# Joint FFN and paged decode stage: the two halves of a K unit are transposed at two neighbouring decode places, and their loads are issued there

## The chip, the cores and the metric

The kernel runs on one core of a Trainium2 chip. The metric is device time in microseconds, as the median of the runs shown; lower is better. TensorE (PE; its weight loads are PEld), VectorE (DVE), ScalarE (ACT), GpSimd (POOL) and SyncE (SP, which here only issues DMAs) work on lists of instructions of their own and meet at semaphores.

## What is computed

One step of a decoder layer in float32, for a prompt of 2048 tokens and for eight sequences of eight new tokens each, whose past of 8192 tokens lies in a paged cache (pages of 128 tokens, 8 heads x 64).

```python
p = x @ w_in                                  # q | k | v | forget gates | pooling channels
att = softmax(q.k / sqrt(d) + c[t] - c[s]) @ v    # c: running sum of log sigmoid of the gates
x1 = LayerNorm(alpha * x + concat(att, pool) @ w_out)
h  = conv3(x1 @ w_up + b_up)                  # causal, depthwise, over positions
x2 = LayerNorm(alpha * x1 + (gelu(gate) * val) @ w_down)
```

The change lies where two parts of this run side by side: the feed-forward part (the last two lines) of the prompt, and the attention of the eight decoding sequences over their cached K and V pages.

## The kernel before

The program is a row of stages: projection, gates and pooling, preparation of the decode, prompt attention, output mix of the prompt, then the **joint stage** (`stage_ffn_decode`), then the output mix and feed-forward part of the decoding tokens. Only the joint stage is touched. It spans some 2014 us, from 1461 to 3475 us of the profile.

**The feed-forward part** sets the order. The prompt goes through in 4 blocks of 512 tokens. A block is 176 weight halves `q`: 88 of the up projection (an *up stretch*), then 88 of the down projection, in two sweeps of 44 (a *down stretch*). A weight half is a [128, 512] half of a [128, 1024] chunk of w_up or w_down. float32 products are made of three passes: ScalarE rounds a half to its high part (`high`, L1779), VectorE makes the low part (`low`, L1883), TensorE multiplies hi x hi, lo x hi, hi x lo (L1640 to L1642). An up half has 12 matmuls of 512 columns on TensorE, a down half 6. `high` and `low` of half q + 3 stand in iteration q of ScalarE's and VectorE's lists. Every fourth up half finishes a pair of gate and value chunks, which goes through ScalarE (copy from PSUM L1803, first tap L1807, gelu L1812) and VectorE (two taps, L1902 and L1904, and the gate product L1913, which stands in the iterations of halves at 0 mod 4). The weight chunks pass through three buffers `raw`; SP issues the load of the chunk three ahead (`load_w`, L1551) once the low parts of the chunk that leaves are made.

**The decode part** is cut into steps, and each step gets a slot behind a weight half. `decode_steps` gives the steps, `has_slot` the slots: 7 of 8 halves in an up stretch; in a down stretch every second half, three times out of four. All five engines walk through the same loop over q and add their part of the step at that q. K and V of a sequence s come in 16 units u of four pages; n = 16 s + u counts the units. For s from 1 to 7 the steps of a unit are three in a row:

- **T**: TensorE turns the probabilities of the unit of the sequence before (`turn_p`), VectorE copies them (`copy_pt`, L1943).
- **E**: ScalarE computes the next exponentials (L1827). VectorE and TensorE have nothing of the decode part here.
- **QV**: TensorE computes the logits QK of unit n (`qk`, L1691 and L1696, right behind the weight half of its slot) and the product with V for the sequence before (`times_v`, L1707). ScalarE copies the logits (L1820). VectorE transposes K for unit n + 1 (`turn_k`, L1937) and takes maxima (`top_of`, L1966).

For s = 0 the steps are Q and R, and K is transposed at R. Between sequences stand steps X.

K arrives with tokens on partitions and has to be transposed in 32 x 32 blocks into `kt` before QK. A unit's K is two **halves** of two pages (2 x 256 KB) each. `kin` has KR = 3 buffers for halves; `kt` holds both halves of one unit. `turn_k(n)` transposes halves 2n and 2n + 1, one after the other, each after its load (`k_in`) and after QK of unit n - 1 (`s_done`), and signals `k_turned` after each. QK of unit n waits for `k_turned` at 2n + 2. On SP, `load_k(half)` (L1572) waits until the half that held the buffer is transposed; at T of unit n both halves 2n + 3 and 2n + 4 are issued. `load_w` calls stand behind them in the same list, so a wait of `load_k` holds up weight loads too. V pages are issued by GpSimd at T (L2074).

```python
def qk(s, u):
    n = UN * s + u
    pe.wait_ge(k_turned, 2 * n + 2)
    if n:
        pe.wait_ge(s_copied, n)
```

Of the kernel before, what the change touches and what calls it, by code (L numbers as in the profile page):

```python
# [1425 lines left out]
def stage_ffn_decode(nc, io, sc, persist):  # L1426
    N, TPB, ST, RAW, UN, PARTS = TB, TB // P, 2, 3, NPG // 4, NPG // 4 + 1
    KR = 3
# [5 lines left out]
    NK = NB * UN  # L1434

    def where(q):
        b, i = q // HB, q % HB
        if i < UPH:
            return b, i, i // 4, i // 2 % 2, i % 2
        return b, i, (i - UPH) // 2, None, i % 2  # L1440

    def is_up(q):
        return q % HB < UPH
# [26 lines left out]
    def part(s, u):  # L1470
        return PARTS * s + 1 + u

    with ExitStack() as ctx:
# [17 lines left out]
        kin = m.sb("kin", [P, KR, 2, AW])  # L1491
        kt = m.sb("kt", [P, 16, P])
# [24 lines left out]
        k_in = [m.sem(f"k_in{i}") for i in range(KR)]  # L1517
# [3 lines left out]
        k_turned, s_done, s_copied, exp_done = m.sem("k_turned"), m.sem("s_done"), m.sem("s_copied"), m.sem("exp_done")  # L1521
# [22 lines left out]
        def _(sp):  # L1544
            def load_w(unit):
                b, i = unit // UNITS, unit % UNITS
                if unit >= RAW:
                    sp.wait_ge(lo_done, 2 * (unit - RAW) + 2)
                src = io["w_up_t"][i // 2, :, i % 2, :, :].rearrange("p c k -> p (c k)") if i < 2 * FC else \
                    io["w_down"][0, (i - 2 * FC) % FC * P:((i - 2 * FC) % FC + 1) * P, :]  # L1550
                sp.dma_start(raw[:, unit % RAW, :], src).then_inc(raw_in[unit % RAW], 16)  # L1551
# [13 lines left out]
            def load_k(half):  # L1565
                s, first = half // (2 * UN), 2 * half
                _, pages = nc.values_load_multi_w_load_instructions(
                    ids[0:1, first:first + 2], engines=(mybir.EngineType.SP,), min_val=0, max_val=NPOOL - 1)
                if half >= KR:
                    sp.wait_ge(k_turned, half - KR + 1)  # L1570
                for j in range(2):
                    sp.dma_start(kin[:, half % KR, j, :], io["cache_k"][ds(pages[j], 1), :, :].rearrange("a t c -> (a t) c"))\  # L1572
                        .then_inc(k_in[half % KR], 16)
# [34 lines left out]
            for q in range(NQ):  # L1608
                b, i, f, gv, hf = where(q)
                if hf == 1 and q // 2 + RAW < NQ // 2:  # L1610
                    load_w(q // 2 + RAW)
                if not is_up(q) and hf == 0:
                    if f == X_LOAD_AT and b + 1 < BLOCKS:
                        load_x(b + 1)
                    if f % FC == R_LOAD_AT:
                        load_r(sweep_of(q))
                if q in step_at:
                    kind, s, u = step_at[q]
                    n = UN * s + u
                    if kind in ("Q", "QV"):  # L1620
                        if u % 2 == 1 and n // 2 + 2 < NK // 2:
                            load_bias(n // 2 + 2)
                        if u == UN - 1 and s + 1 < NB:
                            load_q(s + 1)
                    if kind in ("Q", "T"):
                        turned = n if kind == "Q" else UN * (s + 1) + u
                        for half in (2 * turned + 3, 2 * turned + 4):
                            if half < 2 * NK:
                                load_k(half)
                    if kind == "X" and u == 4 and s + 1 < NB:  # L1630
                        load_vnew(s + 1)
            sp.wait_ge(tails, FC * BLOCKS)
# [245 lines left out]
        def _(dve):  # L1878
# [50 lines left out]
            def scale_row(G, k):  # L1929
                norm.scale_row(dve, norm_links, r[:, k, :], ST * G + k, k)  # L1930

            def turn_k(n):
                for half in (2 * n, 2 * n + 1):
                    dve.wait_ge(k_in[half % KR], 32 * (half // KR + 1))
                    if n:
                        dve.wait_ge(s_done, n)
                    nc.vector.transpose(kt[:, :, half % 2 * 64:(half % 2 + 1) * 64].rearrange("p f (j t) -> p j f t", j=2),  # L1937
                                        kin[:, half % KR, :, :].rearrange("p j (f t) -> p j f t", t=32)).then_inc(k_turned, 1)

            def copy_pt(s, u):  # L1940
                dve.wait_ge(t_done, part(s, u) + 1)
                dve.wait_ge(pv_done, part(s, u))
                nc.vector.tensor_copy(pt[:, :, :, :].rearrange("p s b (h q) -> p s h b q", h=4),  # L1943
                                      ps_t[:, 0:2 * P].rearrange("p (s h b q) -> p s h b q", s=2, h=4, b=4)).then_inc(t_copied, 1)
# [71 lines left out]
            for c in range(0, DC, 2):  # L2016
                rest_of_x(0, c)
            turn_k(0)
            for q in range(NQ):
                b, i, f, gv, hf = where(q)  # L2020
                if q + 3 < NQ:
                    low(q + 3)
                if i in (UPH - 4, UPH - 2):
                    rest_of_g(SWEEPS * FC * b + (i - UPH + 4) // 2)
                if is_up(q) and hf == 0 and (f or gv):
                    conv(b, f if gv else f - 1, 1 - gv)
                    if gv == 0:
                        gate(b, f - 1)
                if not is_up(q):
                    if i == UPH:  # L2030
                        conv(b, FC - 1, 1)
                        gate(b, FC - 1)
                    if hf == 0 and f + 2 < SWEEPS * FC:
                        rest_of_g(SWEEPS * FC * b + f + 2)
                    if hf == 0 and f in X_SPLIT_AT and b + 1 < BLOCKS:
                        rest_of_x(b + 1, 2 * X_SPLIT_AT.index(f))
                    if sweep_end(q):
                        residual(q)
                for k in range(ST):
                    if lag(q, 1 + k):  # L2040
                        measure(sweep_of(q - 1 - k), k)
                    if lag(q, 2 + k):
                        scale_row(sweep_of(q - 2 - k), k)
                if q in step_at:
                    kind, s, u = step_at[q]
                    if kind == "T":
                        copy_pt(s, u)
                    if kind in ("R", "QV"):
                        if u < UN - 1:
                            turn_k(UN * s + u + 1)  # L2050
                        top_of(s, u)
                        if u == UN - 1:
                            ends(s)
                            if s + 1 < NB:
                                turn_k(UN * s + u + 1)
                    if kind == "V" and u == UN - 1:
                        ends(NB)
                    if kind == "X":
                        between(s, u)
# [331 lines left out]
```

## Time and profile before

| | |
|---|---|
| median of 3 runs | 3781.32 us (3780.01 to 3785.74) |
| the profiled execution, device time | 3789.14 us |
| its span in the profile | 3787.5 us |
| busy: PE, PEld | 3275.1 us (86%), 2624.7 us (69%) |
| busy: DVE, ACT, POOL | 2038.9 us (54%), 1705.2 us (45%), 530.3 us (14%) |
| mean granted TensorE clock | 0.928 |
| mean DMA rate | 181 GB/s |

The span covers first to last instruction; the device time includes what lies around it. The shares are means over stages with different limits, so they don't say what bounds the joint stage; for that, stretches and single places have to be read. In a timeline row stand the start in us, the duration, engine and line, and in brackets the engine's idle time just before, with what ended it.

### The profile page before, as it was taken

The page shows a single profiled execution, that of the slowest core. Times are in us where ns is not written, and L with a number is a line of the kernel's source. Part 1 is how long each engine was busy: PE and PEld are TensorE (multiplying, and loading weights), DVE is VectorE, ACT ScalarE, POOL GpSimd, SP SyncE. Part 2 cuts the span into 40 slices and gives each one's busy share as a digit, 9 for nine tenths or more (in the row PEclk, how much of TensorE's full clock was granted, in tenths as well). Part 3 has the DMA queues.
Part 4 walks back from the last instruction along what each step waited for, and adds up shares of the span by engine and source line. Part 5 has one row for each costly group of instructions (what it writes and reads, how often), then busy time and mean ns, then how long its engine had stood idle before and what let it go on. Part 6 is the DMA issues. An engine that isn't in the chain of part 4 may idle for free. (4 is left out here: it accounts for less than half of the span.)

```text
span 3787.5 us, 59667 instructions
## 1 busy us (share of the span) xinstructions
PE 3275.1 (86%) x20516; PEld 2624.7 (69%) x20516; DVE 2038.9 (54%) x3621; ACT 1705.2 (45%) x3435; POOL 530.3 (14%) x758
## 2 busy tenths in 40 slices
PE   6999933788888995999899999899998999996596
PEld 5999911567776884777667777677776777765493
DVE  2111156576766444656677665766666766565121
ACT  2111110566665212466546675456664566653130
POOL 0000000000000440011022111221112211122010
PEclk9999966899999997999999999999999999998558
DMA  4333343522211446567876677776767767574444
GB/s 146 112 110 110 109 126 128 124 57 67 69 46 48 154 144 213 180 213 245 271 285 241 218 251 258 272 264 225 245 229 260 272 241 248 190 248 178 137 156 151
DMA packets 318919, 685.44 MB, mean 181 GB/s; under 512 B 42839, under 2 KB 134903, under 8 KB 309631
## 3 DMA queue, kind: packets, MB, share of 16 engines
q1 hardware_dynamic: 268983, 519.48, 41.7%
q0 software_dynamic: 43840, 144.74, 11.0%
q10 hardware_dynamic: 5808, 17.57, 1.2%
q8 instruction: 159, 2.61, 0.3%
q14 instruction: 129, 1.06, 0.1%
HBM read 601.85 MB, written 80.44 MB: 180 GB/s over the span
## 5 line engine op out<-in xcount | busy, mean ns | idle before, releaser
L1883 DVE TENSOR_TENSOR F_w_lo<-F_raw,F_w_hi 128x512 fp32r<-128x512 f32 x704 | 497.6, 711 | 636.1 <-ACT F_w_hi L1779 635.1
L1779 ACT CAST F_w_hi<-F_raw 128x512 fp32r<-128x512 f32 x704 | 428.9, 614 | 446.0 <-DMA F_raw<-w_down 155.4
L1640 PE MATMUL F_ps_u<-F_x_hi,F_w_hi 128*128 128x512 f32 x1408 | 573.2, 407 | 28.5 <-DVE F_x_lo L1889 28.5
L1641 PE MATMUL F_ps_u<-F_x_lo,F_w_hi 128*128 128x512 f32 x1408 | 553.0, 393 | 0.0
L1642 PE MATMUL F_ps_u<-F_x_hi,F_w_lo 128*128 128x512 f32 x1408 | 552.3, 392 | 0.0
L2074 POOL DMA_DIRECT2D F_vin<-cache_v x512 | 280.6, 548 | 1489.6 <-PE F_ps_d L1707 1418.4
L1640 PEld LDWEIGHTS F_ps_u<-F_x_hi,F_w_hi 128*128 128x128 f32 x1408 | 266.5, 189 | 119.3 <-issue 54.1
L1640 PE MATMUL F_ps_y<-F_w_hi,F_g_hi 128*128 128x512 f32 x704 | 295.8, 420 | 56.3 <-DVE F_w_lo L1883 50.7
L1937 DVE STREAM_TRANSPOSE F_kt<-F_kin 128x1024 f32<-128x1024 f32 x256 | 303.7, 1223 | 40.0 <-PE F_ps_t L1696 23.9
L1642 PEld LDWEIGHTS F_ps_u<-F_x_hi,F_w_lo 128*128 128x128 f32 x1408 | 266.3, 189 | 57.8
L1641 PEld LDWEIGHTS F_ps_u<-F_x_lo,F_w_hi 128*128 128x128 f32 x1408 | 266.7, 189 | 48.7
L1641 PE MATMUL F_ps_y<-F_w_lo,F_g_hi 128*128 128x512 f32 x704 | 283.5, 403 | 0.0
L1642 PE MATMUL F_ps_y<-F_w_hi,F_g_lo 128*128 128x512 f32 x704 | 283.3, 402 | 0.0
L740 DVE TENSOR_TENSOR C_p_lo<-C_ps_t,C_p_hi 128x512 fp32r<-128x512 f32 (+1 forms) x320 | 192.8, 609 | 139.1 <-ACT C_p_hi L786 136.1
L214 PE MATMUL A_ps_p<-A_w_hi,A_x_hi 128*128 128x412 f32 (+1 forms) x680 | 243.6, 358 | 25.8 <-DVE A_w_lo L326 25.8
L777 ACT ACTIVATE C_row<-C_row,C_least 128x1024 f32<-128x1024 f32 (+2 forms) x192 | 173.0, 901 | 171.1 <-DVE C_row L728 139.0
L216 PE MATMUL A_ps_p<-A_w_hi,A_x_lo 128*128 128x412 f32 (+1 forms) x680 | 240.0, 353 | 0.0
L215 PE MATMUL A_ps_p<-A_w_lo,A_x_hi 128*128 128x412 f32 (+1 forms) x680 | 240.0, 353 | 0.0
L786 ACT CAST C_p_hi<-C_ps_t 128x512 fp32r<-128x512 f32 (+1 forms) x320 | 163.4, 517 | 137.4 <-PE C_ps_t L675 136.0
L1803 ACT ACTIVATE F_h<-F_ps_u,F_coef 128x512 f32<-128x512 f32 x176 | 120.7, 686 | 220.2 <-PE F_ps_u L1642 220.2
L675 PE MATMUL C_ps_t<-all_ident,C_row 128*128 128x128 f32 x1088 | 180.6, 283 | 43.4 <-ACT C_row L777 42.4
L1640 PEld LDWEIGHTS F_ps_y<-F_w_hi,F_g_hi 128*128 128x128 f32 x704 | 135.4, 192 | 116.4 <-DVE F_w_lo L1883 77.5
(283 smaller groups left out, 5982.5 us busy)
## 6 DMA issues: line engine op xcount, KB each, us to landing
F_kin<-cache_k SPq DMA_DIRECT2D x512, 256.0 KB, 4.3
F_vin<-cache_v POOLq DMA_DIRECT2D x512, 256.0 KB, 4.6
F_raw<-w_up_t SPq DMA_DIRECT2D x176, 512.0 KB, 6.4
F_raw<-w_down SPq DMA_DIRECT2D x176, 512.0 KB, 5.7
Fs_wu<-w_up_t SPq DMA_DIRECT2D x22, 1024.0 KB, 4.7
sc_qk<-A_qk SPq DMA_DIRECT2D x16, 1024.0 KB, 5.7
Fs_wd<-w_down SPq DMA_DIRECT2D x22, 512.0 KB, 3.3
A_prow<-w_in SPq DMA_DIRECT2D x8, 1028.0 KB, 4.9
```

The source lines that it names most:

```text
L214: nc.tensor.matmul(out, x_hi[:, t % 2, c, :], w_hi[:, c, cols], start=c == 0, stop=False)
L215: nc.tensor.matmul(out, x_hi[:, t % 2, c, :], w_lo[:, c, cols], start=False, stop=False)
L216: last = nc.tensor.matmul(out, x_lo[:, t % 2, c, :], w_hi[:, c, cols], start=False, stop=c == DC - 1)
L675: last = nc.tensor.transpose(ps_t[:, tk % 3, r * P:(r + 1) * P], row[:, n % 2, r, k * P:(k + 1) * P], ident[:, :])
L740: nc.vector.tensor_tensor(p_lo[:, i % PBUF, o:512], ps_t[:, tick_of[i] % 3, o:512], p_hi[:, i % PBUF, o:512].bitcast(F32), ALU.subtract).t ...
L1640: nc.tensor.matmul(out, a_hi, b_hi, start=first, stop=False)
L1641: nc.tensor.matmul(out, a_hi, b_lo, start=False, stop=False)
L1642: return nc.tensor.matmul(out, a_lo, b_hi, start=False, stop=last)
L1779: nc.scalar.copy(w_hi[:, q % 4, :], raw[:, unit % RAW, q % 2 * 512:(q % 2 + 1) * 512]).then_inc(hi_done, 1)
L1883: nc.vector.tensor_tensor(w_lo[:, q % 4, :], raw[:, q // 2 % RAW, q % 2 * 512:(q % 2 + 1) * 512], w_hi[:, q % 4, :].bitcast(F32), ALU.subt ...
L1937: nc.vector.transpose(kt[:, :, half % 2 * 64:(half % 2 + 1) * 64].rearrange("p f (j t) -> p j f t", j=2), kin[:, half % KR, :, :].rearrang ...
L2074: pool.dma_start(vin[j:P:4, n % 2, :, :], io["cache_v"][ds(pages[j], 1), :, :].rearrange("a (b t) c -> (a t) b c", b=4))\
```

## The change

`turn_k` now takes one half. The calls are moved:

- VectorE: the first half of unit n + 1 is transposed at QV of unit n, where both were. The second half is transposed at the E step of the unit itself, one place ahead of the QV whose QK reads it. For s = 0 (and for the first unit of s = 1, at the last R) both halves stay together.
- SP: at T of unit n only half 2n + 3 is loaded; half 2n + 4 is loaded at QV of unit n, its wait being for the transpose at E. At Q nothing changes.

The number of transposes, loads and bytes is the same, and TensorE's, ScalarE's and GpSimd's lists are unchanged.

```diff
@@ SP, the loop over q
-                    if kind in ("Q", "T"):
-                        turned = n if kind == "Q" else UN * (s + 1) + u
-                        for half in (2 * turned + 3, 2 * turned + 4):
-                            if half < 2 * NK:
-                                load_k(half)
+                    if kind == "Q":
+                        load_k(2 * n + 3)
+                        load_k(2 * n + 4)
+                    if kind == "T" and 2 * (n + UN) + 3 < 2 * NK:
+                        load_k(2 * (n + UN) + 3)
+                    if kind == "QV" and 2 * n + 4 < 2 * NK:
+                        load_k(2 * n + 4)
@@ VectorE, turn_k
-            def turn_k(n):
-                for half in (2 * n, 2 * n + 1):
-                    dve.wait_ge(k_in[half % KR], 32 * (half // KR + 1))
-                    if n:
-                        dve.wait_ge(s_done, n)
-                    nc.vector.transpose(kt[:, :, half % 2 * 64:(half % 2 + 1) * 64].rearrange("p f (j t) -> p j f t", j=2),
-                                        kin[:, half % KR, :, :].rearrange("p j (f t) -> p j f t", t=32)).then_inc(k_turned, 1)
+            def turn_k(half):
+                dve.wait_ge(k_in[half % KR], 32 * (half // KR + 1))
+                if half >= 2:
+                    dve.wait_ge(s_done, half // 2)
+                nc.vector.transpose(kt[:, :, half % 2 * 64:(half % 2 + 1) * 64].rearrange("p f (j t) -> p j f t", j=2),
+                                    kin[:, half % KR, :, :].rearrange("p j (f t) -> p j f t", t=32)).then_inc(k_turned, 1)
@@ VectorE, the loop over q
+                    if kind == "E" and u + s:
+                        turn_k(2 * (UN * (s + 1) + u) + 1)
                     if kind in ("R", "QV"):
+                        following = UN * s + u + 1
                         if u < UN - 1:
-                            turn_k(UN * s + u + 1)
+                            turn_k(2 * following)
+                            if kind == "R":
+                                turn_k(2 * following + 1)
                         top_of(s, u)
                         if u == UN - 1:
                             ends(s)
                             if s + 1 < NB:
-                                turn_k(UN * s + u + 1)
+                                turn_k(2 * following)
+                                if kind == "R":
+                                    turn_k(2 * following + 1)
```

VectorE's list in an up stretch, from the T step of unit 46 to its QV step (F_w_lo is a low part, F_cv a tap, F_g the gate product, F_kt the transposed K, F_pt the copy at T, F_tops the maxima; the E step is the one with the gate product). Before:

```order
L1943 COPY F_pt<-F_ps_t 128x2x4x4x8
L1883 TENSOR_TENSOR F_w_lo<-F_raw,F_w_hi 128x512 x2
L1902 SCALAR_TENSOR_TENSOR F_cv<-F_h,F_coef,F_cv 128x512
L1904 SCALAR_TENSOR_TENSOR F_cv<-F_h,F_coef,F_cv 128x512
L1913 TENSOR_TENSOR F_g<-F_cv 128x512
L1883 TENSOR_TENSOR F_w_lo<-F_raw,F_w_hi 128x512
L1937 STREAM_TRANSPOSE F_kt<-F_kin 128x2x16x32 x2
L1966 TENSOR_REDUCE F_tops<-F_logits 128x2
```

The same place in the changed kernel:

```order
L1944 COPY F_pt<-F_ps_t 128x2x4x4x8
L1885 TENSOR_TENSOR F_w_lo<-F_raw,F_w_hi 128x512 x2
L1904 SCALAR_TENSOR_TENSOR F_cv<-F_h,F_coef,F_cv 128x512
L1906 SCALAR_TENSOR_TENSOR F_cv<-F_h,F_coef,F_cv 128x512
L1915 TENSOR_TENSOR F_g<-F_cv 128x512
L1938 STREAM_TRANSPOSE F_kt<-F_kin 128x2x16x32
L1885 TENSOR_TENSOR F_w_lo<-F_raw,F_w_hi 128x512
L1938 STREAM_TRANSPOSE F_kt<-F_kin 128x2x16x32
L1967 TENSOR_REDUCE F_tops<-F_logits 128x2
```

The transpose behind the gate product is the second K half of unit 46; the one behind the next low part is the first half of unit 47. Before, both transposes at that place were of unit 47.

SP's list in a down stretch, from the last of the first K pair of a T step to the next weight load (F_kin is a K page, F_raw a weight chunk; the rows between two pairs read page numbers). Before:

```order
L1572 DMA F_kin<-cache_k 128x512
L1567 TENSOR_LOAD F_ids
L1567 ISA x4
L1572 ISA
L1572 DMA F_kin<-cache_k 128x512
L1572 ISA
L1572 DMA F_kin<-cache_k 128x512
L1551 DMA F_raw<-w_down 128x1024 x4
```

The same place in the changed kernel:

```order
L1572 DMA F_kin<-cache_k 128x512
L1551 DMA F_raw<-w_down 128x1024 x3
L1567 TENSOR_LOAD F_ids
L1567 ISA x4
L1572 ISA
L1572 DMA F_kin<-cache_k 128x512
L1572 ISA
L1572 DMA F_kin<-cache_k 128x512
L1551 DMA F_raw<-w_down 128x1024
```

Three weight loads now stand between the first pair and the second, and the second pair stands ahead of the fourth.

## Rows read from the trace of the kernel before

**Rows 1.** Busy time by stretch: up stretch, down stretch, whole joint stage; columns as in the first row.

```profile
core 0: us, PE busy (x) PEld busy (x) DVE busy (x) ACT busy (x) POOL busy (x), PEclk, DMA share, GB/s
1965.00:2305.00 340.00, 335.36 (x2484) 261.12 (x2483) 227.22 (x346) 223.59 (x429) 65.91 (x107) 0.99 0.70 242
2305.00:2476.00 171.00, 151.01 (x1000) 113.65 (x999) 114.58 (x207) 80.48 (x185) 30.90 (x42) 0.97 0.80 274
1461.00:3475.00 2014.00, 1915.09 (x13408) 1469.45 (x13408) 1315.29 (x2108) 1160.22 (x2360) 357.09 (x550) 0.98 0.70 242
```

**Rows 2.** TensorE's waits in the down stretch 2305 to 2476: us in total, times, longest.

```profile
PE F_ps_y L1640 <- DVE F_w_lo L1883: 17.8, 10, 4.6
```

**Rows 3.** Timeline around E and QV of unit 46, up stretch, E at 0 mod 4.

```profile
2072.70 0.69 ACT L1803 ACTIVATE F_h<-F_ps_u,F_coef 128x512 f32<-128x512 f32 x1 [2.01 <-PE F_ps_u L1642]
...
2076.86 0.69 DVE L1883 TENSOR_TENSOR F_w_lo<-F_raw,F_w_hi 128x512 fp32r<-128x512 f32 x1 [5.15 <-ACT F_w_hi L1779]
...
2079.09 0.69 DVE L1913 TENSOR_TENSOR F_g<-F_cv 128x512 f32<-128x512 f32 x1
...
2080.30 1.24 DVE L1937 STREAM_TRANSPOSE F_kt<-F_kin 128x1024 f32<-128x1024 f32 x1
...
2077.94 0.38 PE L1691 MATMUL F_ps_t<-F_wT,F_sel 128*128 128x128 f32 x2
```

**Rows 4.** Timeline, first and last of the 21 such places: gate product, QK.

```profile
1678.69 0.69 DVE L1913 TENSOR_TENSOR F_g<-F_cv 128x512 f32<-128x512 f32 x1
...
1677.76 0.38 PE L1691 MATMUL F_ps_t<-F_wT,F_sel 128*128 128x128 f32 x2
...
3210.61 0.69 DVE L1913 TENSOR_TENSOR F_g<-F_cv 128x512 f32<-128x512 f32 x1
...
3209.46 0.38 PE L1691 MATMUL F_ps_t<-F_wT,F_sel 128*128 128x128 f32 x2
```

**Rows 5.** Timeline, E at 1 mod 8 in an up stretch.

```profile
2170.42 0.68 DVE L1883 TENSOR_TENSOR F_w_lo<-F_raw,F_w_hi 128x512 fp32r<-128x512 f32 x1
...
2171.29 0.38 PE L1691 MATMUL F_ps_t<-F_wT,F_sel 128*128 128x128 f32 x2
```

**Rows 6.** Timeline, E at the fourth half of an up stretch.

```profile
2001.68 2.74 DVE L1883 TENSOR_TENSOR F_w_lo<-F_raw,F_w_hi 128x512 fp32r<-128x512 f32 x1
...
2002.02 0.46 PE L1691 MATMUL F_ps_t<-F_wT,F_sel 128*128 128x128 f32 x2 [1.06 <-DVE F_pt L1943]
```

**Rows 7.** TensorE after a stop: the stop of 2.62 us, then windows behind two stops.

```profile
1506.20 0.72 PE L1691 MATMUL F_ps_t<-F_wT,F_sel 128*128 128x128 f32 x2 [2.62 <-DVE F_kt L1937]
...
1506.40:1509.70 3.30, 3.30 (x37) 2.02 (x37) 0.74 (x2) 2.12 (x4) 0.00 (x0) 0.50 0.91 273
1572.00:1575.40 3.40, 3.40 (x42) 2.52 (x43) 1.20 (x3) 0.89 (x2) 0.00 (x0) 1.00 0.07 17
```

**Rows 8.** Timeline around E and QV of unit 67, down stretch.

```profile
2386.11 2.95 SPq L1572 DMA_DIRECT2D F_kin<-cache_k  x4
...
2387.28 0.68 DVE L1883 TENSOR_TENSOR F_w_lo<-F_raw,F_w_hi 128x512 fp32r<-128x512 f32 x1
...
2389.10 3.76 SPq L1551 DMA_DIRECT2D F_raw<-w_down  x3
...
2395.37 0.62 ACT L1779 CAST F_w_hi<-F_raw 128x512 fp32r<-128x512 f32 x1 [4.72 <-DMA F_raw<-w_down]
...
2396.02 0.69 DVE L1883 TENSOR_TENSOR F_w_lo<-F_raw,F_w_hi 128x512 fp32r<-128x512 f32 x1 [3.18 <-ACT F_w_hi L1779]
...
2395.12 0.38 PE L1691 MATMUL F_ps_t<-F_wT,F_sel 128*128 128x128 f32 x2
```

**Rows 9.** Weight loads of the down stretch 1801 to 1965, issue to landing.

```profile
DMA to landing us min/median/max: 3.1/6.3/9.5
```

**Rows 10.** Timeline around E and QV of unit 64, down stretch, with x loads.

```profile
2348.78 0.69 DVE L1883 TENSOR_TENSOR F_w_lo<-F_raw,F_w_hi 128x512 fp32r<-128x512 f32 x1 [10.42 <-ACT F_w_hi L1779]
...
2342.07 0.38 PE L1691 MATMUL F_ps_t<-F_wT,F_sel 128*128 128x128 f32 x2
...
2349.53 0.80 PE L1640 MATMUL F_ps_y<-F_w_hi,F_g_hi 128*128 128x512 f32 x1 [4.64 <-DVE F_w_lo L1883]
```

More of the change, by code:

```diff
@@ L2018, in _ @@
             turn_k(0)
+            turn_k(1)
             for q in range(NQ):
```

## The prediction

> **What bounds the kernel.** The change touches the joint stage alone, so I first read busy time by stretch: of the 2014 us of that stage TensorE is busy for 1915, and in an up stretch for 335.4 of 340 [rows 1]. TensorE sets the pace there and has next to no reserve: whatever makes it wait is paid. Next the waits: in a down stretch it waits 17.8 us for the low parts of the weights [rows 2], and those waits lead back to loads. Last, the timeline at the places that the change touches: who is early there, VectorE with its list of the E step, or TensorE with QK.
>
> A word on names: a **place** is one decode slot, n is the K unit whose QK stands there, and "k mod 4" is the weight half's number within its block. QK of unit n needs both K halves of n. Before, both are transposed one whole unit ahead. After, the second is transposed in the E step, one place ahead of the QK that needs it. So the question is whether VectorE is through with its E step when TensorE arrives at QK.
>
> **Part 1, up stretches: the second transpose now comes just before its reader.** VectorE runs its list in order, and at E the transpose stands behind low(q+3), and where they fall there, the taps and the gate product. Take unit 46, E at 0 mod 4 [rows 3]: ScalarE gets the finished up product at 2072.70 (it waited 2.01 us for TensorE), goes through copy, table load and gelu, and rounds the next weights; VectorE's low starts at 2076.86, its gate product ends at 2079.09 + 0.69 = 2079.78; a transpose of 1.24 us would end at 2081.02. TensorE started this QK at 2077.94. It would wait 3.08 us. Nothing that the change removes stands ahead in this chain: VectorE was idle 5.15 us before that low, waiting for ScalarE, which waited for TensorE. So the wait is tied to TensorE's own time and comes back at each such place, however late TensorE already is.
>
> I did this for all 83 E places in up stretches: end of VectorE's last instruction of the step + 1.24 - start of QK.
> - E at 0 mod 4, ordinary: 21 places, 11 with about 2.84 and 10 with 3.08. First and last [rows 4]: 1678.69 + 0.69 + 1.24 - 1677.76 = 2.86; 3210.61 + 0.69 + 1.24 - 3209.46 = 3.08. Together 62.0 us; three more right after a down stretch add 1.9.
> - E at 1 mod 8: 11 places, 2170.42 + 0.68 + 1.24 - 2171.29 = 1.05 each [rows 5], 11.5 us.
> - E at the fourth half of an up stretch: 3 places, 2001.68 + 2.74 + 1.24 - 2002.02 = 3.64 [rows 6] and two like it, 10.5 us. The ten or so at 2 mod 4 that are late, mostly by under 0.2, give 6.2 us in all, a few others 0.8.
> - 29 places are early enough and cost nothing; what hides them is the weight half that TensorE still has to do.
>
> Sum 93 us. Bounds: 80, if waits of about 0.1 to 0.2 us vanish and one in ten of the rest is absorbed; 100, if the signal to TensorE adds 0.1 us at 54 places and the delayed low part adds a little.
>
> The Trainium skill (Vector Engine (DVE) Microarchitecture Reference, section 3.8) says the transposing front end sustains one element per cycle and lane; by it and the 0.96 GHz that its page "Trainium Kernel Development and Optimization" (NeuronCore Architecture) gives VectorE, 1024 elements would be an estimated 1.07 us, and this term some 9 us less. The trace has 1.24 us for the instruction, and the trace decides.
>
> **Part 2, the clock after a stop.** Stops of 2.6 to 3.2 us occur in this stage already. After one of 2.62 us TensorE's granted clock was 0.50 (1.2 GHz) for 3.3 us, after one of 2.73 us it stayed at 1.00 (2.4 GHz) [rows 7]. 3.3 us at half clock lose about 1.7. There will be 24 stops of about 3 us in up stretches (21 + 3). I take every second one: 20 us. Ends: 0, and 41 if each is followed by it.
>
> **Part 3, down stretches: the same wait, against earlier weight loads.** Taken alone it would be as bad: at unit 67 low starts at 2396.02, 2396.02 + 0.69 + 1.24 = 2397.95, and QK started at 2395.12: 2.83 us late [rows 8]. 24 of 29 such places are late, 85 us together. But here the chain is another: ScalarE had waited 4.72 us for w_down. That load was issued at 2389.10, right behind four K loads that took SP 2.95 us from 2386.11, themselves held by the two transposes, and it landed 6.3 us after its issue; the shortest landing of such a load is 3.1 us [rows 8, 9]. After the change only one transpose (1.24 us less) and two K loads (1.5 us of issue less, of which 1.1 counts, since the low part that frees the buffer ended at 2387.28 + 0.68) stand before it, 2.3 us in all, and 512 KB less is ahead of it: at the stretch's mean of 274 GB/s [rows 1] that is 1.9 us, or nothing where the load waits for V pages instead. I take 0.8, so 3.1 us earlier in all, with 2.3 and 4.2 as the ends. Then 17 places that are late by 1.9 to 3.3 cost near nothing (2 us), five late by 3.9 to 5.0 about 1.1 each (5.5), and the two that load x there are another matter: at unit 64 TensorE waited 4.64 us anyway, but after its QK; now QK waits too, until 2348.78 + 0.69 + 1.24 = 2350.71, and its 2.8 us no longer lie under the wait, so it resumes near 2353.5 instead of 2349.53: 4.0 us, less some 0.5 [rows 10], 7 for two. The second K pair now goes ahead of another weight load: 0, if TensorE has its 1.5 us of issue in hand, or 27 x 1.5 = 40; that load brings no long wait now (the waits of rows 2 are ten, 1.8 us on average), so I stay near the low end, 5 us. Term: 2 + 5.5 + 7 + 5, about 20 us. Ends: -5 (the relief also takes a tenth of three times 17.8 us) and 85 (no relief).
>
> Unchanged and free: number of transposes, loads and bytes; s = 0, where both halves stay together; SP's new wait for the second transpose, which ends before the low part that its next weight load waits for. The first half's load has three places (over 9 us) where it had five, against 6.3 us to landing for a weight load that is as large as the pair [rows 9]: covered; if not, VectorE is late at QV, where low parts are one weight half ahead.
>
> **Sum.** 93 + 20 + 20 = 133 us on the profiled execution's 3789.1: 3922. The median of the runs shown is 7.8 us below that execution: **3914 us**. A measurement of this kernel can tell about 0.2%, 7.6 us, from no change.
>
> **Rivals.**
> - *Down stretches get no relief* (0.15). Weight loads come no earlier, all 85 us are paid: 93 + 20 + 85 = 198, 3979 us. For it: the same bytes per round must come. Against: the issue itself is 2.3 us earlier, and landings of 3.1 us occur [rows 9]. The Trainium skill (DMA: Bandwidth & Descriptors, "Issuing engines are not separate DMA queues") says that transfers of all issuers interleave on the same 16 engines; by that spreading the K loads moves bytes and saves none, which is this rival. The trace of before can't settle it.
> - *Half the waits are absorbed* (0.12). After a stop ScalarE and VectorE are ahead and the next place is in time. Then 46 + 10 + 5 = 61: 3842 us. Against: the chain of rows 3 begins anew at each up product.
> - *Faster* (0.04): the transposes at E end before QK, and the earlier weight loads remain. Place: down stretches; it decides where 3.1 us of relief exceeds each lateness and the up chain is shortened by as much. Price: three down stretches with 17.8 us of waits [rows 2], half of it gone: 27 us less, 3754. It needs the gate product at 2079.78 to be 3.1 us earlier, for which nothing in the change is a reason.
> - *Nothing to be seen* (0.03): stops in up and gains in down cancel, or both transposes still stand together; but in the order they stand apart at 112 units.
>
> Forecast 0.66. Faster than by 0.2% 0.04, within it 0.03, slower 0.93. **Range** 3861 to 3985: below, 80 + 5 - 5 = 80 (3861); above, 3979 of the first rival with a little more clock; full ends together would be 100 + 41 + 85, 4007, and are left out with the absorbed case's lower part.
>
> **What would show it.** TensorE waiting for F_kt from VectorE in the QK line: some 75 waits, 110 us in all where rows of before have few; longest above 3 us, at E 0 mod 4. Up stretches near 370 us instead of 340; more stretches at clock 0.50. In down stretches w_down landings nearer 5 us, and ScalarE's longest wait for them shorter. Wrong would be: no waits at that line in up stretches, or down stretches longer by 25 us and more each.

## The result, and the profile after

The changed kernel takes 3946.95 us in the median (4 runs, 3942.76 to 3951.31). The kernel before, run beside it, takes 3783.53 us (4 runs, 3780.01 to 3791.03). The ratio is 1.0432, with a 95% interval from 1.0409 to 1.0455: slower by 163.4 us. The profiled execution has 3948.76 us of device time and a span of 3947.1 us. The forecast was 3914 us with a range up to 3985: right in sign, with a mechanism that is there, and 33 us too small. This part is above all about those 33 us.

The page's rows of the changed kernel: busy time, the granted clock in 40 slices, and the two groups that the change ties together (busy us, mean ns of one, idle time before it and its releaser).

```profile
PE 3343.6 (85%) x20516; PEld 2648.9 (67%) x20516; DVE 2062.2 (52%) x3621; ACT 1712.6 (43%) x3435; POOL 529.0 (13%) x758
...
PEclk9999966999999979999999999999998999999558
...
L1938 DVE STREAM_TRANSPOSE F_kt<-F_kin 128x1024 f32<-128x1024 f32 x256 | 316.3, 1238 | 100.0 <-PE F_ps_t L1698 84.2
...
L1693 PE MATMUL F_ps_t<-F_wT,F_sel 128*128 128x128 f32 x512 | 132.4, 344 | 139.1 <-DVE F_kt L1938 138.9
```

The instruction counts are those of before, but TensorE's are longer by 68.5 us (3275.1 before), and the matmul line with which QK begins has 139.1 us of idle time ahead of it. TensorE's waits over the span say the same (total us, times, longest):

```profile
PE F_ps_t L1693 <- DVE F_kt L1938: 138.9, 65, 7.9
...
PE F_ps_y L1642 <- DVE F_w_lo L1885: 32.3, 22, 3.1
```

The same two waits in the kernel before:

```profile
PE F_ps_y L1640 <- DVE F_w_lo L1883: 50.7, 31, 6.1
PE F_ps_t L1691 <- DVE F_kt L1937: 12.6, 11, 2.7
```

So roughly 126 us of waits came in at QK and 18 us left at the weights; smaller waits fell by some 15 us more.

Busy time by stretch, changed kernel: the four up stretches, three down stretches, and the whole joint stage (columns as in [rows 1]).

```profile
core 0: us, PE busy (x) PEld busy (x) DVE busy (x) ACT busy (x) POOL busy (x), PEclk, DMA share, GB/s
1461.00:1823.80 362.80, 336.02 (x2344) 255.16 (x2345) 215.99 (x305) 185.72 (x358) 30.65 (x56) 0.95 0.60 203
2007.70:2370.10 362.40, 333.56 (x2374) 253.80 (x2373) 219.98 (x329) 216.84 (x411) 63.57 (x102) 0.96 0.63 213
2561.90:2925.60 363.70, 333.57 (x2339) 253.21 (x2338) 220.57 (x338) 211.34 (x406) 61.37 (x98) 0.96 0.61 208
3130.70:3484.00 353.30, 327.87 (x2286) 248.60 (x2285) 214.16 (x332) 210.96 (x408) 63.57 (x102) 0.97 0.60 204
1823.80:2007.70 183.90, 166.65 (x1090) 123.75 (x1089) 125.93 (x215) 85.86 (x194) 33.41 (x46) 0.95 0.77 272
2370.10:2561.90 191.80, 168.64 (x1089) 124.65 (x1088) 123.10 (x215) 86.84 (x198) 33.06 (x46) 0.94 0.75 262
2925.60:3130.70 205.10, 171.16 (x1124) 125.79 (x1124) 123.13 (x205) 87.52 (x199) 35.25 (x50) 0.93 0.72 252
1461.00:3635.80 2174.80, 1982.62 (x13408) 1492.57 (x13408) 1338.63 (x2107) 1167.51 (x2360) 356.87 (x550) 0.95 0.65 224
```

The same four up stretches before, cut at the same instructions:

```profile
1461.50:1801.50 340.00, 322.73 (x2345) 248.45 (x2346) 214.16 (x304) 184.54 (x358) 30.65 (x56) 0.98 0.64 216
...
1982.40:2306.30 323.90, 319.26 (x2374) 248.82 (x2374) 215.95 (x327) 215.72 (x411) 63.62 (x102) 0.99 0.70 239
...
2488.70:2811.30 322.60, 318.73 (x2339) 248.32 (x2339) 216.27 (x338) 209.75 (x406) 61.41 (x98) 0.99 0.68 236
...
2998.50:3322.70 324.20, 317.27 (x2285) 245.77 (x2284) 210.77 (x331) 210.38 (x408) 63.61 (x102) 0.99 0.65 223
```

**Where the 163 us are.** The spans of the two profiled executions differ by 3947.1 - 3787.5 = 159.6 us, and all of that is in the joint stage: 2174.8 - 2014.0 [rows 1] = 161 us. A stretch's length less TensorE's busy time is its idle time, and since the instructions are the same, a growth of busy time is the price of the clock:

| | length | idle | busy |
|---|---|---|---|
| joint stage | +161 | 98.9 to 192.2: +93 | +67.5 |
| four up stretches | 1310.7 to 1442.2: +131.5 | 32.7 to 111.2: +78.5 | +53 |
| four down stretches | 703.2 to 732.5: +29 | +15 | +14 |

So 93 us are stops, and 67 us are the same work at a lower granted clock.

**One place.** The timeline of the changed kernel around QK of unit 46, the place of [rows 3]:

```profile
2115.84 0.69 DVE L1885 TENSOR_TENSOR F_w_lo<-F_raw,F_w_hi 128x512 fp32r<-128x512 f32 x1 [5.43 <-ACT F_w_hi L1781]
...
2118.07 0.69 DVE L1915 TENSOR_TENSOR F_g<-F_cv 128x512 f32<-128x512 f32 x1
2118.68 1.24 DVE L1938 STREAM_TRANSPOSE F_kt<-F_kin 128x1024 f32<-128x1024 f32 x1
2119.98 0.49 PE L1693 MATMUL F_ps_t<-F_wT,F_sel 128*128 128x128 f32 x2 [2.89 <-DVE F_kt L1938]
```

It is the chain that the prediction wrote down: VectorE idle until ScalarE's rounding, low part, taps, gate product, transpose, and only then QK. The forecast was a wait of 3.08 us, and it is 2.89 us.

**The clock after a stop.** Windows of the changed kernel behind three stops of the same kind (2.67, 2.90 and 2.89 us), the granted clock in the column ahead of the DMA share:

```profile
1681.70:1685.10 3.40, 3.40 (x37) 1.85 (x35) 1.56 (x3) 0.89 (x2) 0.00 (x0) 0.50 0.13 34
1698.80:1705.60 6.80, 6.21 (x55) 3.83 (x56) 3.63 (x6) 1.57 (x3) 0.28 (x1) 0.50 0.26 81
2119.90:2123.30 3.40, 3.32 (x54) 2.26 (x55) 1.73 (x3) 1.08 (x3) 0.00 (x0) 1.00 0.51 154
```

The clock is at its lower level (0.50, 1.2 GHz) for 3.4 us after the first and for 6.8 us around the second (it fell 0.6 us before QK began), and stays at the upper level (1.00, 2.4 GHz) after the third. By the clock's own record the up stretches spend 121.7 us at half clock, against 20.9 us before.

**A down stretch.** The same view around the E step of unit 70 (SPq rows are DMA issues). The K pair at 2505.40 is the one of QV of unit 69, the pair at 2507.96 the one of T of unit 70, the pair at 2518.97 the one of QV of unit 70:

```profile
2503.87 0.33 SPq L1580 DMA_DIRECT2D F_wT<-sc_wT  x1
2505.40 0.87 SPq L1572 DMA_DIRECT2D F_kin<-cache_k  x2
2506.32 0.43 SPq L1551 DMA_DIRECT2D F_raw<-w_down  x1
2507.96 0.85 SPq L1572 DMA_DIRECT2D F_kin<-cache_k  x2
2508.86 1.00 SPq L1551 DMA_DIRECT2D F_raw<-w_down  x2
...
2514.58 0.33 SPq L1551 DMA_DIRECT2D F_raw<-w_down  x1
2518.97 0.88 SPq L1572 DMA_DIRECT2D F_kin<-cache_k  x2
...
2516.29 0.62 ACT L1781 CAST F_w_hi<-F_raw 128x512 fp32r<-128x512 f32 x1 [2.24 <-DMA F_raw<-w_down]
2516.95 0.69 DVE L1885 TENSOR_TENSOR F_w_lo<-F_raw,F_w_hi 128x512 fp32r<-128x512 f32 x1 [2.06 <-ACT F_w_hi L1781]
2517.55 1.24 DVE L1938 STREAM_TRANSPOSE F_kt<-F_kin 128x1024 f32<-128x1024 f32 x1
2518.85 0.49 PE L1693 MATMUL F_ps_t<-F_wT,F_sel 128*128 128x128 f32 x2 [1.78 <-DVE F_kt L1938]
```

Three weight loads stand between the pairs of T and QV of one unit, 11.0 us here. But only one stands between the pair of QV and the pair of T of the next unit, and these two are issued 2.56 us apart. It is so all along the down stretches: 29 times the pair of T follows the other one by 2.55 to 6.8 us, with one weight load between them. Here the pair of QV also stands behind the load of F_wT, which waits for QK. So the weight load behind the pair of T still has both pairs a few microseconds ahead of it, much as before the change. It lands 7.4 us after its issue, and QK waits 1.78 us at a place where the forecast had next to nothing.

### The profile page after: what moved, and what is told of

Read it like the earlier page. It is cut to its first block and busy times, and to the rows that moved or that the text cites. A ratio compares the mean times of both kernels' runs of the same rounds, so it can differ in the third digit from the quotient of the medians.

```text
span 3947.1 us, 59667 instructions
## 1 busy us (share of the span) xinstructions
PE 3343.6 (85%) x20516; PEld 2648.9 (67%) x20516; DVE 2062.2 (52%) x3621; ACT 1712.6 (43%) x3435; POOL 529.0 (13%) x758
## 5 line engine op out<-in xcount | busy, mean ns | idle before, releaser
L1938 DVE STREAM_TRANSPOSE F_kt<-F_kin 128x1024 f32<-128x1024 f32 x256 | 316.3, 1238 | 100.0 <-PE F_ps_t L1698 84.2
L1693 PE MATMUL F_ps_t<-F_wT,F_sel 128*128 128x128 f32 x512 | 132.4, 344 | 139.1 <-DVE F_kt L1938 138.9
L1693 PEld LDWEIGHTS F_ps_t<-F_wT,F_sel 128*128 128x128 f32 x512 | 88.3, 207 | 204.6 <-DVE F_kt L1938 171.6
L786 ACT CAST C_p_hi<-C_ps_t 128x512 fp32r<-128x512 f32 (+1 forms) x320 | 163.4, 517 | 137.4 <-PE C_ps_t L675 136.0
```

Source lines behind the costliest of these rows:

```text
L1693: nc.tensor.matmul(out, sel[:, st, :], wT[:, n // 2 % 2, (u % 2) * P:(u % 2 + 1) * P], start=True, stop=False, skip_group_check=True)
```

## Experiments

The theory on trial: the second K half's transpose stands behind low(q+3), the taps and the gate product in VectorE's list of the E step, QK waits for it, and each stop of 2.6 us and more may be followed by half clock. The rivals: the moved loads are to blame; the down stretches pay in full; the busy time's growth has another source than the stops. "Up" and "down" below are the summed lengths of the four stretches of each kind; before they are 1310.7 and 703.2 us, in the changed kernel 1442.2 and 732.5. They come from one profiled execution of each kernel, the times from all its runs. The first four experiments ran on one chip, beside a kernel before of 3782.24 us, the other four on a second chip, beside one of 3780.37; the ratios are to the kernel before on the same chip.

### Transpose first in the E step

```diff
                 b, i, f, gv, hf = where(q)
+                if step_at.get(q, ("", 0, 0))[0] == "E" and sum(step_at[q][1:]):
+                    turn_k(2 * (UN * (step_at[q][1] + 1) + step_at[q][2]) + 1)
                 if q + 3 < NQ:
                     low(q + 3)
...
-                    if kind == "E" and u + s:
-                        turn_k(2 * (UN * (s + 1) + u) + 1)
```

> The changed kernel, with one thing moved: at E the transpose of the second K half stands ahead of everything else in VectorE's step (ahead of the low part, the taps and the gate product) instead of behind it. Theory (the loss comes from what stands ahead of the transpose in VectorE's list at E): VectorE is idle for 3 to 5 us before that low part in most up places, so the transpose is done before TensorE arrives; TensorE's waits for the transposed K fall from 138.9 us to under 25, time 3765 to 3790 us. Rival (a transpose one place ahead of its reader is late wherever it stands, or its load is late): waits of 60 us and more, over 3860 us.

Measured: 3787.94 us against 3782.24 before, 1.0017 [1.0005, 1.0029]. TensorE's waits in this kernel:

```profile
PE F_ps_y L1642 <- DVE F_w_lo L1885: 46.3, 26, 3.1
...
PE F_ps_t L1693 <- DVE F_kt L1938: 18.9, 26, 2.6
```

Its second up stretch:

```profile
1980.20:2307.20 327.00, 321.52 (x2373) 249.66 (x2372) 216.66 (x328) 216.01 (x411) 63.77 (x102) 0.99 0.69 236
```

The wait at QK falls from 138.9 to 18.9 us (26 times, longest 2.6), up is 1321.3 and down 697.4 us. The transpose is in the same place, the loads are where the change has them, and only its position in one engine's list of that step differs: that is worth 159 us. The loads can't be the cause of the slowdown. VectorE is free while it waits for ScalarE (5.43 us in the timeline above), and there the transpose costs little. It isn't free: the kernel with the moved loads alone (the third experiment) has the same loads and both transposes together, and is 16 us faster (in the profiled executions up is 13 us shorter and down 9).

### The second transpose one place earlier, at T

```diff
-                    if kind == "QV" and 2 * n + 4 < 2 * NK:
-                        load_k(2 * n + 4)
+                    if kind == "E" and 2 * (n + UN) + 4 < 2 * NK:
+                        load_k(2 * (n + UN) + 4)
...
                         copy_pt(s, u)
-                    if kind == "E" and u + s:
-                        turn_k(2 * (UN * (s + 1) + u) + 1)
+                        if s + 1 < NB and u + s:
+                            turn_k(2 * (UN * (s + 1) + u) + 1)
```

> The second K half is transposed at T, two places ahead of its QK instead of one, and its buffer's next load is issued at E instead of QV. Theory: one more weight half (2.7 us in an up stretch) exceeds nearly every lateness there (at most 2.9 us outside the starts of up stretches), so waits for the transposed K fall under 20 us and the clock comes back with them: 3765 to 3790 us. If spreading the transposes is worth something by itself, it is under 3776, below the kernel before by more than 0.2%. Rival: over 3860.

Measured: 3766.46 us, 0.9961 [0.9946, 0.9976]: faster than before. The wait at QK is 20.4 us (24 times), the one for low parts 30.8. Up is 1322.7, still 12 above before; down is 669.3, 34 below. So moving half of the K work, transpose and load, has a gain in the down stretches, once the transpose is out of QK's way. Which of the two brings it is told by the square of runs below.

### The moved loads alone, in the kernel before

```diff
-                    if kind in ("Q", "T"):
-                        turned = n if kind == "Q" else UN * (s + 1) + u
-                        for half in (2 * turned + 3, 2 * turned + 4):
-                            if half < 2 * NK:
-                                load_k(half)
+                    if kind == "Q":
+                        load_k(2 * n + 3)
+                        load_k(2 * n + 4)
+                    if kind == "T" and 2 * (n + UN) + 3 < 2 * NK:
+                        load_k(2 * (n + UN) + 3)
+                    if kind == "QV" and 2 * n + 4 < 2 * NK:
+                        load_k(2 * n + 4)
```

> The kernel before, with the moved loads alone: one K half is loaded at T and one at QV, while both transposes stay together at QV of the unit before. Theory (weight loads of the down stretches stand behind the K loads, and half of these gone helps): waits for low parts of the weights in down stretches fall from 50.7 us towards 32, time 15 to 25 us below the kernel before, 3760 to 3770. Rival (the same bytes over the same 16 engines: nothing saved): 3775 to 3791, waits for low parts as before.

Measured: 3771.82 us, 0.9967 [0.9955, 0.9979]. The loads' half of the change, alone, gains 10 us by the medians and 12 by the ratio: up 1308.6, down 688.4. The whole slowdown, and a little more, is the transposes' half. The time lies between the two ranges, and the way named by the theory carries only part of it. The waits for low parts, all of them in down stretches, fell by 4 us and not by near 19:

```profile
PE F_ps_y L1642 <- DVE F_w_lo L1885: 46.8, 27, 5.4
```

TensorE's idle time in the down stretches fell by 13 us (65.7 to 52.5), the rest of it in several small waits.

### The stops filled with work

In the changed kernel, six products of 256 columns each go ahead of QK at 21 late places in up stretches.

```diff
+            def keep_busy(count):
+                for _ in range(count):
+                    nc.tensor.matmul(ps_d[:, 2 * P:4 * P], ident[:, :], sel[:, :, :].rearrange("p a b -> p (a b)"),
+                                     start=True, stop=True, skip_group_check=True)
...
+                    if kind == "QV" and is_up(q - 1) and step_at.get(q - 1, ("",))[0] == "E" and i > 1 and (i - 1) % 4 == 0:
+                        keep_busy(6)
                     if kind in ("Q", "QV"):
                         qk(s, u)
```

> The changed kernel, with added work: at the 21 places of an up stretch where E is at 0 mod 4 (outside a stretch's first half), TensorE does six more products of 256 columns into unused PSUM columns before it waits for the transposed K. They are estimated at 2.6 us a place, what the stop there lasts, and feed nothing. Theory (a stop of 2.6 to 2.9 us costs the stop and, after it, a stretch at half clock): the stops there are filled with work, waits for the transposed K fall by some 50 us, TensorE's time at half clock in up stretches falls from 122 us by more than half, and the time falls by 25 to 40 us against the changed kernel, to 3907 to 3922. Rival (time at half clock has another cause, or costs nothing): within 8 us of 3947, or slower by what the products overrun.

One sentence on what is computed: the added products write into the bank in which the running sums of P V lie and start a new sum there, so the decoded tokens' outputs are changed, while all other instructions are the changed kernel's. Measured: 3912.40 us, 34.6 less than the changed kernel; to the kernel before the ratio is 1.0348 [1.0333, 1.0363], against 1.0432, which makes 32 us. The wait at QK, 138.9 us in the changed kernel:

```profile
PE F_ps_t L1693 <- DVE F_kt L1945: 87.2, 55, 10.3
```

The timeline of this kernel at one filled stop:

```profile
2101.60 2.75 PE L1704 MATMUL F_ps_d<-F_sel,all_ident 128*128 128x256 f32 x12
2104.65 0.38 PE L1693 MATMUL F_ps_t<-F_wT,F_sel 128*128 128x128 f32 x1 [0.30 <-DVE F_kt L1945]
```

Its four up stretches:

```profile
1456.40:1810.00 353.60, 335.66 (x2393) 258.42 (x2394) 216.32 (x305) 185.51 (x358) 30.74 (x56) 0.98 0.61 209
1996.00:2349.70 353.70, 341.46 (x2445) 263.33 (x2444) 219.66 (x329) 216.68 (x411) 63.74 (x102) 0.98 0.64 218
2542.90:2895.90 353.00, 341.08 (x2423) 263.04 (x2422) 220.52 (x338) 210.88 (x406) 61.54 (x98) 0.99 0.63 215
3097.80:3445.60 347.80, 332.26 (x2333) 254.18 (x2332) 214.20 (x332) 211.25 (x408) 63.75 (x102) 0.99 0.62 208
```

QK still starts when the transpose is done, so the stops' own length is not given back; up is 1408.1 instead of 1442.2 us, 34.1 less, although TensorE has more to do. Time at half clock in up stretches falls from 121.7 to 42.2 us, by 79.5, and half of that is 40. What was removed is only the idleness in the stops, so their price by way of the clock is shown: 32 to 35 us for 21 stops, on average 1.5 to 1.6 us, on top of the 2.6 to 2.9 us of each.

### Apart only where E lies in a down stretch

```diff
+    place_of = {step: q for q, step in step_at.items()}
+
+    def apart(n):
+        return n > UN and n < NK and not is_up(place_of["E", n // UN - 1, n % UN])
...
-                    if kind == "E" and u + s:
+                    if kind == "E" and apart(UN * (s + 1) + u):
                         turn_k(2 * (UN * (s + 1) + u) + 1)
...
-                            if kind == "R":
+                            if not apart(following):
                                 turn_k(2 * following + 1)
```

> The changed kernel with the second transpose at E only for units whose E lies in a down stretch; for the others both transposes stand together at QV of the unit before, as in the kernel before. Loads as changed. This prices the down stretches by themselves. By the traces of before and of the change (down stretches 703 and 732 us together) the theory gives up stretches as in the kernel before and down stretches 29 us longer: 3805 to 3815, less up to 10 us that the moved loads are worth in the stretches between. The forecast's term was 20 us (3803). The rival of the prediction that the weight loads give no relief: 85 us, 3868.

Measured: 3814.23 us against 3780.37, 1.0088 [1.0065, 1.011]: 34 us. Up is 1311.1, as before; down is 734.3, as in the changed kernel (732.5). The two kinds of stretch are separate accounts: these 34 us and the 131.5 by which up grew in the changed kernel come to 165, where it lost 163. The rival that down stretches get no relief (85 us) falls. The 34 us are net of what the moved loads bring: against the kernel that has the moved loads alone (down 688.4), the transpose at E makes the down stretches 46 us longer.

### Together in up stretches, at T in down stretches

The second load is at E in both, as in the second experiment; apart(n) now asks for the T step, and the call stands there. The rest is as in the fifth.

```diff
+        return n > UN and n < NK and not is_up(place_of["T", n // UN - 1, n % UN])
...
+                        if s + 1 < NB and apart(UN * (s + 1) + u):
+                            turn_k(2 * (UN * (s + 1) + u) + 1)
```

> Transposes two places ahead (at T) in down stretches, both together at QV of the unit before in up stretches; loads at T and at E. In the run with the transpose at T everywhere the down stretches took 669 us together against 703 before, the up stretches 1323 against 1311. Theory (the two gains and losses belong to the stretches and add): 12 us below that run, 3752 to 3760. Rival (they don't add, since the same loads serve both): 3762 to 3772.

Measured: 3754.86 us, 0.9936 [0.9919, 0.9953]: the fastest here, below both kernels (its profiled execution took 3748.67, 6 us less than the median). Its second up and second down stretch:

```profile
1968.00:2290.10 322.10, 317.64 (x2373) 247.63 (x2372) 215.71 (x327) 215.40 (x411) 63.63 (x102) 1.00 0.71 239
2290.10:2462.40 172.30, 161.70 (x1089) 122.72 (x1088) 122.73 (x217) 86.83 (x198) 32.60 (x46) 0.97 0.83 292
```

The down stretch is 19.5 us shorter than in the changed kernel (191.80), with 292 GB/s where that has 262. Up sums to 1302.4, down to 671.2.

### Its two parts, each without the other

Two more kernels fill the square. The diffs are to the sixth kernel. First, the second transpose at T with the load at QV:

```diff
-        return n > UN and n < NK and not is_up(place_of["T", n // UN - 1, n % UN])
+        return n > UN and n < NK and True
...
-                    if kind == "E" and 2 * (n + UN) + 4 < 2 * NK:
-                        load_k(2 * (n + UN) + 4)
+                    if kind == "QV" and 2 * n + 4 < 2 * NK:
+                        load_k(2 * n + 4)
```

> Transpose of the second half at T, its buffer's next load at QV as in the change. With the run that differs in the load alone (at E) it tells what the place of the load is worth. Theory (what counts in down stretches is how much stands ahead of a weight load in SP's list and queue, and at E the pair stands between two weight loads that are both not urgent): some 5 us slower than with the load at E, 3768 to 3774. Rival (the spread transposes alone make the gain): within 3 us of it, 3764 to 3769.

Then both transposes together at QV, with the load at E:

```diff
-        return n > UN and n < NK and not is_up(place_of["T", n // UN - 1, n % UN])
+        return n > UN and n < NK and False
```

> Both transposes together at QV as in the kernel before, one half loaded at T, the other at E. With the run that has loads at T and QV (3771.8) it tells whether the place of the load matters with the transposes unmoved. Theory of the place of the load: 3764 to 3769. Rival (the spread transposes alone made the difference): 3769 to 3775.

Measured, with the ratio to before and its interval:

| second half's transpose | load at QV | load at E |
|---|---|---|
| at QV, with the first | 3771.82, 0.9967 [0.9955, 0.9979] | 3761.43, 0.9951 [0.9933, 0.9968] |
| at T | 3776.85, 0.9994 [0.998, 1.0008] | 3766.46, 0.9961 [0.9946, 0.9976] |
| at E | 3946.95, 1.0432 [1.0409, 1.0455] | not tried |

The load at E instead of QV gains 10 us in either row by the medians. Each row has a run from either chip, though; by the ratios it is 6 us in the first row, where the intervals overlap, and 12 in the second. The traces bear it out: its column has the shorter down stretches (677.3 against 688.4, 669.3 against 684.4). The transpose at T costs 5 us by the medians, 10 and 4 by the ratios: down is shorter by 4 to 8, but up is longer by 14, with waits at QK (20 us against 11 to 12). The sixth kernel takes the better of each. Both of the last two times lie outside both ranges given: 3776.85 is above 3774, so the place of the load counted for more than was thought, and 3761.43 is below 3764. Why the place of the load counts stays open: the theory (how much stands ahead of a weight load) was not tested by itself. Whether the split at E with both loads at T would pay was not tried.

## Why the prediction was right, and which step was off

- **Part 1, stops in up stretches: right.** Forecast 93 us (80 to 100). Measured: 84.5 us of waits at the places forecast, and 78.5 us of added idle time, since other waits fell by 6; the latter is just below the lower end. All 21 ordinary places at 0 mod 4 wait, by 2.63 to 2.67 and 2.89 to 2.90 us where 2.84 and 3.08 stood [rows 3, 4], so each is some 0.2 us shorter: 58.1 us for 62.0. The places at 1 mod 8 came to 11.2 for 11.5 us, though in another way: ten of 0.86 us, and one of 2.64 (unit 44) that nobody foresaw. The fourth half of an up stretch came to 4.65 where 3.64 stood [rows 6], 14.0 us for 10.5, and the 6.2 us at 2 mod 4 did not come. The assumption behind the term, that the wait is tied to TensorE's own time and isn't absorbed, held, and with it fell the rival of half the waits absorbed.
- **Part 2, the clock after a stop: the failing step.** "I take every second one: 20 us", with 41 as the upper end. Measured: 67 us over the stage and 53 in up stretches. Two of its factors were too small. Of 22 new stops of 2.63 to 2.90 us (the 21 at 0 mod 4 and unit 44), 15 go with half clock, and the three at a fourth half all do, where half of 24 was assumed. And it lasts longer than the 3.3 us of [rows 7]: of the 15, eight times 3.4 us and seven times 6.8, and the three 6.8 each. 8 x 3.4 + 10 x 6.8 = 95 us at half clock; the record has 121.7 - 20.9 = 101 more. The rest lies mainly behind two stops of 2.62 us in the part with s = 0, which are about as long before (2.62 and 2.73): half clock there grew from 3.4 to 10.2 us. Half of the 101 is lost, 50 us, beside the 53 us by which busy time grew. One row of each outcome had been read, and its duration taken for all. The filled stops give 1.5 to 1.6 us for each, which bears the sign and the size out by a run. The 14 us of clock in down stretches had no term at all.
- **Part 3, down stretches: near in size by luck.** Forecast 20 us, all of it waits; measured 15 us of idle time and 14 of clock, and 34 us in the run that had this part alone. Its working fails at the relief of the weight load, 3.1 us and 512 KB less ahead of it. The prediction took the pair at QV out of the way of that load, but in the list it comes back one weight load ahead of the pair of T (unit 70, above), so most of what was ahead of the load still is. The landings stay at a median of 6.4 to 6.6 us in three down stretches instead of falling toward 5. The waits say the same: the 24 late places wait 43.8 us instead of 85, which is 1.7 us of relief for each. The 22 of them without x loads wait 29.7 us where 7.5 was forecast, sixteen of them by 0.4 to 4.8 us, though the place that was worked out, unit 67, doesn't wait, as forecast. The two with x loads wait 6.17 and 7.87 us, 14 for the 7 forecast. Against that the waits for low parts fell by 18 us and others by 10, which was not in the term. The second pair's own cost, put at 5 with an end at 40, was not separated in the changed kernel; the square shows that where that load stands is worth some 10 us.
- **Sum.** 93 + 20 + 20 = 133 was forecast. Measured 78.5 + 15 of stops, and 53 + 14 of clock: 161. The stops were 93 us where the forecast had 113, the clock 67 where it had 20. The two misses have opposite signs, so that the sum is nearer than its terms is luck.
- **The signs named beforehand.** QK's wait: 65 times and 138.9 us, for 75 and 110. Its longest was to be above 3 us and at 0 mod 4: there it is 2.90, and the longest, 7.9 us, is at a down place with x loads. Up stretches: "near 370 us instead of 340". The second is 362.4 us, but the 340 us of [rows 1] began 17 us inside the down stretch before it; cut at the instructions that stretch took 323.9 us before, so it grew by 38.5 us where 30 was forecast. ScalarE's longest wait for w_down: 8.3 us instead of 12.0, as said. Landings nearer 5 us: wrong.

When the lower clock began is told by the trace, why is not: in the changed kernel's up stretches each of the ten spells of 6.8 us at new stops began while TensorE still stood, and each of the eight of 3.4 us up to 1.2 us after it had resumed. Why 7 of the 22 stops had none stays open; no run separates it. The Trainium skill (TensorE: Matmul & The Clock Gate, "HAM oscillation — how this bites in real kernels") tells of a kernel whose pauses between bursts of matmuls make each next burst start at the lower clock. The trace agrees in part: 18 of 25 new stops in up stretches did.

## What to carry to other kernels

Before a piece of work is moved to a later place, list what stands ahead of it in its engine's own list there, and compare its end with its reader's start; if the engine idles earlier in that same step, put the piece in front of the wait (159 us here, and all but 16 us of what the moved transpose cost). List the order around the whole loop: what is moved away from one reader can come up right ahead of the next round's, as the K pair did. Price each stop of TensorE by its length and by the clock behind it, from all such stops in the trace and not from one. And move a load and the work that frees its buffer in separate experiments: here one half of the edit gained 12 us and the other lost more than ten times that.

## What the runs showed of the hardware

- New stops of 2.6 to 2.9 us on TensorE went with 3.4 or 6.8 us at half clock in 15 of 22 cases; keeping TensorE busy in 21 of them removed 79.5 of 121.7 us at half clock and 32 to 35 us of time, 1.5 to 1.6 us per stop.
- Splitting four loads into two pairs didn't take them out of the way of the weight load behind: in the down stretches the pair of QV stood one weight load ahead of the next pair of T and was issued 2.55 to 6.8 us before it, 29 times. Median landings of the weight loads didn't improve (6.2 to 6.4 us before, 6.4 to 6.6 after).
- The place of one small load in SP's list, with the same bytes, shortened the down stretches by 11 us with the transposes together and by 15 us with them apart (QV to E); the rate in the second down stretch went from 275 to 285 GB/s in the first case.
